# Ten late modulation slabs summed by VectorE from a transposed layout, and gates spread through a scratch row

### Which function is being tuned?

```python
mx = silu(c) @ w_mod + b_mod                    # c: (2048,)   w_mod: (2048, 12288)
mc = silu(c_ctx) @ w_mod + b_mod
sh1, sc1, gt1, sh2, sc2, gt2 = split(mx, 6)     # six rows of 2048
sh1c, sc1c = mc[:2048], mc[2048:4096]           # of the context only these are used
hx = rmsnorm(x, norm1_g) * (1 + sc1) + sh1
...                                             # projection, gated linear attention, short convolution
x = x + gt1 * (concat(o, y_conv) @ w_out)
h2 = rmsnorm(x, norm2_g) * (1 + sc2) + sh2
x = x + gt2 * ((silu(h2 @ w_gate) * (h2 @ w_up)) @ w_down)
out = rmsnorm(x, final_g)
```

### What does the change do?

Ten mods (8 to 11, 14, 15, 20 to 23) become `fold` jobs: their slab is stored transposed, so that a partition holds output columns and the sum runs along the row. TensorE skips them. VectorE multiplies each of four 128x2048 blocks by the silu row, with the sum accumulated. The bias is added in columns; the eight gate folds are written to a row in device memory and read back spread over the partitions. The order of jobs changes: folds behind conv 0, 2, 4 and 6, outproj 0 and 2, up (0,0), (0,1), (0,2) and down (0,0). A slab whose last user is a fold is released by VectorE. The gate rows' chain stands in SyncE's program ahead of the loads of `xres`.

```diff
@@ -100,27 +105,27 @@
             mod(mods[s])
     for ch in range(8):
         jobs.append(("conv", ch, t["w_conv"][ch], KC, 384))
-        if ch < 4:
-            mod(8 + ch)
+        if ch % 2 == 0:
+            fold(8 + ch // 2)
     for n in range(4):
         jobs.append(("outproj", n, t["w_out"][n], KC, 512))
-        if n < 2:
-            mod(14 + n)
+        if n % 2 == 0:
+            fold(14 + n // 2)
     gt2 = [20, 21, 22, 23]
     for pi, (c0, nch) in enumerate(PIECES):
         for s in range(nch // 4):
             jobs.append(("gate", (pi, s), t["w_ffn_gate"][c0 // 4 + s], KC, 512))
-            if gt2:
-                mod(gt2.pop(0))
             jobs.append(("up", (pi, s), t["w_ffn_up"][c0 // 4 + s], KC, 512))
             if gt2:
-                mod(gt2.pop(0))
+                fold(gt2.pop(0))
         if pi == LAST:
             for n in range(2):
                 jobs.append(("last", n, t["w_last"][n], nch, 1024))
         else:
             for n in range(4):
                 jobs.append(("down", (pi, n), t["w_ffn_down"][pi * 4 + n], nch, 512))
+                if gt2:
+                    fold(gt2.pop(0))
     return jobs
 
...
@@ -177,6 +182,8 @@
         for j in range(6):
             i = n * 6 + j
             steps.append(("group", j))
+            if n % 2 == 1 and j < 4:
+                steps.append(("fold", j))
             if i >= 4 and i % 4 == 0 and i // 4 <= NT:
                 steps.append(("out", i // 4 - 1))
...
@@ -556,6 +564,8 @@
             pe.matmul(ps[:, 0:128], lhsT=rows, rhs=consts[:, 0, :], start=True, stop=True).then_inc(P.sem, P.tick("rows"))
             pe.wait_ge(V.sem, V.at("scT"))
             for i, (kind, n, _, nk, cols) in enumerate(JOBS):
+                if kind == "fold":
+                    continue
                 slab, landed = slab_of(i)
                 if kind == "q":
...
@@ -1008,14 +1028,25 @@
             def mod_columns(n):
                 v, q4 = n // 4, n % 4
                 dve.wait_ge(P.sem, P.at("modx", n))
-                if v in (2, 5):
-                    dve.wait_ge(gate_bias_in, 16 if v == 2 else 32)
-                    gate = bc[:, q4 * 512:(q4 + 1) * 512]
-                    dve.tensor_tensor(out=gate, in0=B.of("modx", n)[:], in1=gate, op=ALU.add).then_inc(V.sem, V.tick("bc", n))
-                else:
-                    dve.tensor_tensor(out=modT[:, VI[v], q4 * 4:(q4 + 1) * 4, :], in0=B.of("modx", n)[:, 0:8].rearrange("p (j t) -> p j t", t=2),
-                                      in1=bmT[:, n, :].unsqueeze(2).to_broadcast([128, 4, 2]), op=ALU.add).then_inc(V.sem, V.tick("modT", n))
+                dve.tensor_tensor(out=modT[:, VI[v], q4 * 4:(q4 + 1) * 4, :], in0=B.of("modx", n)[:, 0:8].rearrange("p (j t) -> p j t", t=2),
+                                  in1=bmT[:, n, :].unsqueeze(2).to_broadcast([128, 4, 2]), op=ALU.add).then_inc(V.sem, V.tick("modT", n))
                 B.give(V, "modx", n)
+
+            def fold(n, b):
+
+                i = MOD_AT[n]
+                slab, landed = slab_of(i)
+                acc = stat[:, 24 + 4 * (n % 2):28 + 4 * (n % 2)]
+                if b == 0:
+                    dve.wait_ge(*landed)
+                    dve.wait_ge(A.sem, A.at("silu_c", n // 20))
+                dve.scalar_tensor_tensor(out=slab[:, b, :], in0=slab[:, b, :], scalar=1.0, in1=silu_c[n // 20][:],
+                                         op0=ALU.mult, op1=ALU.mult, accum_out=acc[:, b:b + 1]).then_inc(V.sem, V.tick())
+                if b == 3:
+                    V.known[("job", i)] = V.n
+                    dve.wait_ge(V.sem, V.n)
+                    out = bmT[:, n, :] if n // 4 in (2, 5) else modT[:, VI[n // 4], n % 4 * 4:n % 4 * 4 + 4, 0]
+                    dve.tensor_tensor(out=out, in0=acc, in1=bmT[:, n, :], op=ALU.add).then_inc(V.sem, V.tick("folded", n))
 
             def late(i):
...
@@ -1188,7 +1219,7 @@
                 i = resid[0]
                 resid[0] += 1
                 dve.wait_ge(P.sem, P.at(*key))
-                dve.wait_ge(V.sem, gate)
+                dve.wait_ge(gate_in, 16 * gate)
                 back = 2 if i < 130 else 6
...
@@ -1280,19 +1311,22 @@
                             conv_group(n, at)
                             if at == 0:
                                 late(i)
+                        elif what == "fold":
+                            fold(8 + n // 2, at)
                         elif what == "forward":
                             forward(at)
                         elif what == "out":
                             out(at)
                 elif kind == "outproj":
+                    if n % 2 == 1:
+                        for b in range(4):
+                            fold(14 + n // 2, b)
                     if n == 3:
                         dve.wait_ge(V.sem, V.n)
                         dve.scalar_tensor_tensor(out=AB[:, 4, :], in0=modT[:, 3, :, 0], scalar=1.0, in1=gT[:, 16:32], op0=ALU.add, op1=ALU.mult).then_inc(V.sem, V.tick())
                         dve.tensor_copy(out=AB[:, 5, :], in_=modT[:, 2, :, 0]).then_inc(V.sem, V.tick("AB2"))
                     for t in range(NT):
-                        residual((kind, n, t), V.at("bc", 8 + n), n)
-                        if t == 0:
-                            late(i)
+                        residual((kind, n, t), n + 1, n)
                         if n == 3:
                             if t >= 1:
                                 normalise2(t - 1)
@@ -1308,7 +1342,7 @@
                 elif kind == "last" and n == 1:
                     for t in range(NT):
                         for q in range(4):
-                            residual(("last", t, q), V.at("bc", 20 + q), q)
+                            residual(("last", t, q), 5 + q, q)
                             if (t, q) == (1, 2):
                                 dve.wait_ge(fg_in, 16)
...
@@ -1330,10 +1364,11 @@
                     after = (n[0], n[1] + 1) if n[1] * 4 + 4 < PIECES[n[0]][1] else (n[0] + 1, 0)
                     V.known[("upfree", after)] = V.n
                 elif kind == "down":
+                    if n[0] == 0 and n[1] < 2:
+                        for b in range(4):
+                            fold(22 + n[1], b)
                     for t in range(NT):
-                        residual((kind, n, t), V.at("bc", 20 + n[1]), n[1])
-                        if t == 0:
-                            late(i)
+                        residual((kind, n, t), 5 + n[1], n[1])
 
 
...
@@ -1343,7 +1378,9 @@
                     _, _, src, nk, cols = JOBS[i]
                     b, turn = place[i]
                     if turn > 1:
-                        pool.wait_ge(P.sem, P.at("job", user[b, turn - 1]))
+                        j = user[b, turn - 1]
+                        line = V if JOBS[j][0] == "fold" else P
+                        pool.wait_ge(line.sem, line.at("job", j))
                     elif b == NSLAB:
                         pool.wait_ge(V.sem, V.at("x", NH - 1, "xn"))
...
@@ -1388,8 +1425,18 @@
                 buf = xt_turn(x)[0]
                 sp.dma_start(out=xt[buf][:], in_=xs[(x + 8) % 16]).then_inc(xt_in[buf], 16)
 
-            def load_gate_bias(v):
-                sp.dma_start(out=bc[:], in_=bmod[v].partition_broadcast(128)).then_inc(gate_bias_in, 16)
+            def load_c(v):
+                sp.dma_start(out=c_row[v][:], in_=c_d.partition_broadcast(128)).then_inc(c_in, 16)
+
+            def load_gates(n0):
+                for q in range(4):
+                    v, count = n0 // 20, 16 * (n0 // 20 * 4 + q + 1)
+                    sp.wait_ge(V.sem, V.at("folded", n0 + q))
+                    sp.dma_start(out=gate_d[v, q].rearrange("(p b) -> p b", b=4), in_=bmT[:, n0 + q, :]).then_inc(gate_out, 16)
+                    sp.wait_ge(gate_out, count)
+                    if v == 0 and q == 0:
+                        sp.wait_ge(A.sem, A.at("silu_c", 0))
+                    sp.dma_start(out=bc[:, q * 512:(q + 1) * 512], in_=gate_d[v, q].partition_broadcast(128)).then_inc(gate_in, 16)
 
             sp.dma_start(out=pack[:], in_=pack_d).then_inc(pack_in, 16)
             for x in range(NH + NT):
@@ -1401,11 +1448,14 @@
                     sp.dma_start(out=glagb[:], in_=glag_d.partition_broadcast(128)).then_inc(glag_in, 16)
                 if kind == "g" and n == 0:
                     sp.wait_ge(V.sem, V.at("u", *UNITS[-1], "kf"))
-                    load_gate_bias(2)
-                if kind == "mod" and n == 20:
+                    load_c(0)
+                if kind == "up" and n == (0, 0):
+                    sp.wait_ge(P.sem, P.at("ft", NT - 1, 1))
+                    load_c(1)
                     sp.wait_ge(V.sem, V.at("outproj", 3, NT - 1))
-                    load_gate_bias(5)
+                    load_gates(20)
                 if kind == "outproj" and n == 0:
+                    load_gates(8)
                     sp.wait_ge(P.sem, P.at("f", NT - 1, "og"))
```

(75 more changed lines are left out.)

### What does the profiler show before the change?

The page is one execution under the profiler, slowest core; times in us unless marked ns, Lnnn a source line. Parts: engine busy times, 40 slices in busy tenths (PEclk is TensorE's granted clock), DMA queues, the critical chain, the costliest instruction groups (busy, mean ns, idle before and its releaser), DMA issues.

```text
span 1709.7 us, 21736 instructions; the slowest of 8 cores (1704.5 to 1709.7 us)
## 1 busy us (share of the span) xinstructions
PE 1605.0 (94%) x8110; PEld 751.4 (44%) x8110; DVE 549.1 (32%) x942; ACT 346.2 (20%) x686; POOL 284.3 (17%) x251
## 2 busy tenths in 40 slices
PE   2598989998999999999999999999999999999997
PEld 2343444444444444444444444444444444444443
DVE  2366731794355522243110220110220011220046
ACT  4310650464323211132001001000001100000124
POOL 1000000000000003341000351000450000540048
PEclk9699899999999999999999999999999999999998
DMA  9999596667889795954987355543455352465433
GB/s 231 191 169 163 180 169 97 109 100 135 130 132 152 124 229 117 147 87 85 147 139 123 55 93 86 87 70 54 75 99 91 57 87 39 73 104 93 73 90 159
DMA packets 50534, 198.29 MB, mean 116 GB/s; under 512 B 2656, under 2 KB 2816, under 8 KB 46976
## 3 DMA queue, kind: packets, MB, share of 16 engines
q0 software_dynamic: 43952, 159.56, 57.3%
q1 hardware_dynamic: 6480, 37.35, 6.3%
HBM read 348.06 MB, written 8.39 MB: 208 GB/s over the span
## 4 chain that ended last, share of the span: by engine, by line
PE 80%; DMA 9%; DVE 4%; POOL 2%; issue 2%; ACT 2%; another core or an unknown queue 0%; POOLq 0%; DVEq 0%; ACTq 0%; SPq 0%
PE psf L417 54%; PE psf L693 15%; PE psf L574 4%; DMA xt<-xs 3%; DMA slab<-w_kv 2%; POOL xres L1358 2%; PE psf L663 2%; DMA slab<-w_in 2%; DMA slab<-w_out 2%; PE psf L426 1%; PE psf L411 1%; PE psf L683 1%; ACT junkbc L709 1%; PE psf L437 1%; DVE kf L1087 1%
## 5 line engine op out<-in xcount | busy, mean ns | idle before, releaser
L417 PE MATMUL psf<-h2T,slab 128*128 128x512 bf16 x2688 | 582.0, 379 | 0.0
L417 PEld LDWEIGHTS psf<-h2T,slab 128*128 128x128 bf16 x2688 | 262.7, 98 | 319.2 <-issue 4.0
L1358 POOL TENSOR_TENSOR xres<-xres,etmp 128x512 f32<-128x512 f32 x160 | 219.6, 1377 | 234.9 <-DVE etmp L1195 225.2
L693 PE MATMUL psf<-slab,hT 128*128 128x512 bf16 x1152 | 249.1, 379 | 0.0
L417 PE MATMUL psf<-hxT,slab 128*128 128x512 bf16 x1024 | 225.3, 379 | 0.1
L1327 DVE TENSOR_TENSOR hT<-psf,sgate 128x512 bf16<-128x512 f32 x88 | 60.9, 692 | 481.2 <-PE psf L417 481.2
L931 ACT ACTIVATE sgate<-psf 128x512 bf16<-128x512 f32 x88 | 52.5, 597 | 779.9 <-PE psf L417 761.2
L1195 DVE TENSOR_TENSOR etmp<-psf,bc 128x512 f32<-128x512 f32 x160 | 110.6, 691 | 279.9 <-PE psf L693 175.9
L693 PEld LDWEIGHTS psf<-slab,hT 128*128 128x128 bf16 x1152 | 112.7, 98 | 135.9
L417 PEld LDWEIGHTS psf<-hxT,slab 128*128 128x128 bf16 x1024 | 99.2, 98 | 119.2 <-issue 4.3
L417 PE MATMUL psf<-slab,hxT 128*128 128x512 bf16 x512 | 116.0, 382 | 0.2 <-DMA slab<-w_in 0.2
(11 more groups left out here) (196 smaller groups left out, 1056.6 us busy)
## 6 DMA issues: line engine op xcount, KB each, us to landing
slab<-w_mod POOLq DMA_DIRECT2D x24, 2048.0 KB, 17.8
slab<-w_ffn_gate POOLq DMA_DIRECT2D x11, 2048.0 KB, 16.0
slab<-w_ffn_up POOLq DMA_DIRECT2D x11, 2048.0 KB, 16.1
slab<-w_ffn_down POOLq DMA_DIRECT2D x12, 1536.0 KB, 12.5
xt<-xs SPq DMA_DIRECT2D x16, 1024.0 KB, 11.4
slab<-w_in POOLq DMA_DIRECT2D x6, 2048.0 KB, 28.6
slab<-w_conv POOLq DMA_DIRECT2D x8, 1536.0 KB, 24.1
xres<-xs SPq DMA_DIRECT2D x8, 1024.0 KB, 13.6
```

Source lines behind the costliest of these rows:

```text
L417: ins = pe.matmul(ps, lhsT=lhs(k), rhs=rhs(k), start=(k == 0), stop=(k == KC - 1))
L693: ins = pe.matmul(ps[:], lhsT=hT[:, c, t * 128:(t + 1) * 128], rhs=slab[:, c, :], start=(c == 0), stop=(c == nk - 1))
L1358: pool.tensor_tensor(out=x, in0=x, in1=added_in(added[0])[:], op=ALU.add).then_inc(G.sem, G.tick("res", added[0]))
```

### What were the times without the change?

| what | value |
|---|---|
| time, median of 3 (lowest, highest) | 1712.29 us (1711.09, 1712.93) |
| profiled execution, span of the slowest core | 1709.7 us (cores 1704.5 to 1709.7) |
| PE busy | 1605.0 us, 94% |
| DVE, ACT, POOL busy | 549.1, 346.2, 284.3 us |
| DVE busy in 600 to 620, 660 to 680 and 840 to 860 us | 5.74, 4.23 and 0.69 of 20 us |
| the loads of `xres` are issued | from 594.4 us on |
| the slab loads of outproj 0, mod 14, outproj 1 are issued | 605.2, 625.9, 646.7 us |
| outproj 0 starts on PE, last tile of its residual added | 647.3, 677.4 us |
| granted TensorE clock, 760 to 780 us | 0.83 (1.00 in the slices of 20 us from 440 to 760) |

### What did the forecast say?

TensorE, busy almost without a gap from the conv jobs to the end, was taken as the bound; -21 + 1 + 5 + 14 + 5 + 3 = +7 us gave 1719 us, range 1699 to 1735 us.

### Faster or slower?

Change in run time: +2.6%.

The kernel after the change takes 1755.9 us (median of 5 runs, the lowest 1751.65), against 1712.29 us before (lowest 1711.09): ratio 1.0259, 95% interval 1.022 to 1.0298. It was forecast to be slower, by 7 us; it is slower by some 40 (43.6 by the medians, 40.6 by the lowest times). The profiled execution has a span of 1750.1 us, against 1709.7 us, so it is 40.4 us longer. Medians are over all executions and ratios leave out those slowed on one die at a lower clock; as the kernel before, too, took some 17 us longer in many executions on some chips (1730 instead of 1712 us), lowest times are set against lowest times.

What follows compares the result with a forecast made beforehand.

Steps and rivals of the forecast that it cites:

- work and waits taken off TensorE: Ten slabs' matmuls, eight gate spreadings and two turnings into columns, 18 us, plus some 3 us of `mrow` waits: 21 us gained.
- waits in the conv jobs: VectorE's products, 9.2 us a slab, spread over the conv jobs, would cost TensorE perhaps 1 us.
- waits at outproj 1 and 2: At outproj 1, late `xres` loads meet two slabs: TensorE could wait 22 us; part may hide, so 14 counted.
- new wait at the last outproj's transposes: Tile 0's normalised row comes about 15 us into the job, transposes due at 10.4: 4 to 5 us more on `xn`.
- wait at down 1: Down 1's load waits for fold 22 and stands behind fold 23's: another 5 us of waiting.
- lower clock behind the waits: After the gaps in TensorE's work its lower clock would cost about 3 us.
- A product takes 2.3 us and a slab 9.2 us on VectorE: Added on VectorE, estimated from 746 ns for 504 elements: 2.3 us for a block of 2048, 9.2 us for a slab.
- the discount: At outproj 1, part of the possible 22 us wait may hide, so only 14 us were counted.

### Why was the prediction right in its direction and wrong in its size?

The main cause of the outcome: TensorE was relieved by about what was forecast, but the weight slabs come just in time, and the change put more transfers, and later ones, in front of them. TensorE's new waits, 45 us of them for slabs, add up to 52 us, and the lower clock behind them costs about 10 us more. This is the forecast's sum beside what the two profiles show, in us:

| term of the sum | forecast | in the profiles |
|---|---|---|
| work and waits taken off TensorE | -21 | -23.1 (20.2 busy, 2.9 of waits for `mrow`) |
| waits in the conv jobs | +1 | +9.5 |
| waits at outproj 1 and 2 | +14 | +22.4 |
| new wait at the last outproj's transposes | +5 | +7.3 |
| wait at down 1 | +5 | +12.8 |
| lower clock behind the waits | +3 | about +9.7 |
| sum | +7 | +38.6; the span grew by 40.4 |

**The step that failed** is the size given to the waits and to the clock behind them: every one of the five terms was too small, together 28 us against 61.7. The largest misses are the conv jobs (1 us for 9.5), the wait at outproj 1 that was derived as 22 us and then cut to 14, down 1 (5 for 12.8) and the clock (3 for 9.7). The places were nearly all foreseen; one transfer, the gates' way through device memory, had no term of its own.

Taken away one after the other, from the change back to TensorE's relief alone (by the lowest times, each beside the kernel before on its chip, which took 1711 to 1715 us), the parts are: VectorE's products 21.5 us (+40.6 to +19.0), the late `xres` loads 8.7 us (+19.0 to +10.3), the gates' way through device memory 24.2 us (+10.3 to -13.9). What is left is the gain of 13.9 us; TensorE relieved alone gave 13.0 us. These sizes hold for this order of taking away. With the products in place, moving the `xres` loads early gained at most 4 us, since their wait of 20.3 us came back as 21.8 us at conv 7; in the kernel before, late `xres` loads alone cost 16.1 us. Without the products, early `xres` loads in the new order of jobs and the old order of jobs gave the same time (+10.3 us both), but with the waits at other jobs (conv 7 and down 1 against conv 2 and 4 and the feed-forward); with the products, putting down 1 ahead of a modulation slab gained 9.6 us. The 24.2 us were measured in the old order and without products only.

Point by point, with what was forecast:

- **TensorE is relieved of 21 us.** Right as a term of the sum. In the traces 16 matmuls of a slab side by side take 0.98 us. The Trainium skill, "TensorEngine Tiling (Array Packing)", section "Performance Considerations", says that weights of 32 columns allow four tiles of the array at once; the trace agrees, with 61 ns a matmul in such a group against 216 ns in the others. As a gain standing alone it is too much: the kernel before with TensorE relieved and nothing else gained 13 us, since 5.3 us of it became new waits for the slabs of conv and outproj jobs. In the feed-forward's first piece, where slabs land early, the gain came in full: 7.8 us for four parts beside 1.2 us of clock, and the rows give 7.4.
- **A product takes 2.3 us and a slab 9.2 us on VectorE.** Right: 2.28 us for most, 93.4 us for the forty. The row that the forecast named for it does not lead there, though: 746 ns for 504 elements would be 3.0 us for 2048 in proportion.
- **Some 1 us in the conv jobs.** Missed. There was a wait of 9.2 us for conv 7's slab: it is issued at 596.6 us, only 3.4 us after that of the modulation part ahead of it (593.2), whose issue had waited for VectorE to finish the part before. Without the products this wait is 0.4 us; without them and with the `xres` loads early it is 12.6 us. So the slab has no room to spare, and either the products or the `xres` loads make it late.
- **4 to 5 us more at the last outproj's transposes.** Nearly right: a new wait of 7.3 us beside the old one of 5.0; the first normalised row came 17.6 us into the job and not 15. Without the products only the 5.0 us are left.
- **22 us at outproj 1, of which 14 were counted.** The mechanism was right and the discount was wrong: nothing hid. The sum was 53 us of transfers (two slabs and the eight `xres` loads) against 27.7 us until the slab is due; that makes 25 and not the 22 us stated. In the trace the transfers took 52.7 us (645.5 to 698.2) and the slab was due after 32.7, as they begin 5 us ahead of outproj 0. So the wait was 20.3 us, and the 22 came near it partly by chance. Another 3.8 us came at outproj 2, whose slab is issued behind the eight late additions.
- **5 us at down 1.** Too small: 12.8 us. The slab of a modulation part and down 1's, issued at 978.5 and 988.2 us, landed one after the other; the wait went when down 1 stood ahead of that part. Without the products some 8 to 10 us of it stayed, so the order makes most of it.
- **3 us of lower clock.** Too small: some 9.7 us behind the five new waits, as in 680 to 700 us, where the granted clock was 0.53 and eight matmuls took 3.44 instead of 1.89 us.
- **A term that was missing: the gates' way through device memory.** It was counted only as what delays the `xres` loads. Each of eight spread loads moves just 0.26 MB in 128 rows of 2 KB, and the queue that does them took 7.2% of 1750.1 us (126 us) against 6.3% of 1709.7 us (108 us) before: 18 us more, some 2.3 us for each gate if all of it is theirs. With no products and the jobs in the old order, the kernel took 1724.2 us with the gate rows and 1698.1 us without them, on chips where before took 1713.8 and 1712.0 us. For the change itself this is not shown: behind the first two and the fifth and sixth of its eight spread loads (499.4, 547.1, 887.6 and 943.0 us) TensorE hardly waited (0.3 us in all), and three of the others (596.9, 651.5 and 998.0 us) stand ahead of the waits at conv 7, outproj 1 and down 1, to which they add some 1 to 3 us of transfers each.

Not settled is how the 24.2 us of the gate rows divide between their 18 us of transfer time, the 10 us from issue to landing of each small store, and what else a slab loses when it lands a little later; nor what the gate rows cost in the new order or with the products in place, which was not run by itself.

### What carries over to other kernels?

Before work is taken off a busy engine, look at what lands just in time for it: there the gain turns into waits for transfers (here over 5 of 20 us), and a transfer added can cost its full time (here 24 us for 18 us of transfers, in the old order without the products). Moving transfers to another stretch helps only where there is room: the `xres` loads, moved, made the next slab late instead. Give every wait its price in clock as well (here some 10 us behind 52 us of new waits). Count a small spread load by its rows and not by its bytes, and load all rows of a kind at once. When a slab's release moves to another engine's program, work out anew when the next slab is issued and what stands in the queue ahead of it. When a sum of transfer times gives a wait, do not discount it without a row that shows what would hide it.

### What did the runs show of the hardware?

In these two views the transfer time of a packet hardly depended on its size, 2 or 8 KB. This is the view of transfers after, in 504 to 530 us, with one gate's spread load in q1 (queue: packets, MB, share of the 16 engines' time):

```profile
q0 software_dynamic: 998, 3.36, 77.6%
q1 hardware_dynamic: 144, 0.26, 11.4%
```

And this is 818 to 846 us of the same kernel, with the spread load of the c row, four times as long in each partition:

```profile
q0 software_dynamic: 467, 1.85, 37.3%
q1 hardware_dynamic: 144, 1.05, 9.2%
```

In q1, 0.26 MB took 11.4% of 26 us on 16 engines, 0.33 us a packet; 1.05 MB in as many packets took 9.2% of 28 us, 0.29 us a packet. The share differed between gates, from 3.1% of 37 us to 11.4% of 26 us, so 1.1 to 3.0 us each. A store of 2 KB in 128 pieces took next to no transfer time (0.3% of 26 us on 16 engines), but 2.7 to 6.1 us from issue to landing for the first four gates of the kernel after and some 10 us for the last four; what makes the difference was not tested. A product on VectorE, 128x2048 in bf16 with its sum accumulated, took 2.28 us.
